# The smaller weight chunk first in six-feature groups, and weight rounding six chunks ahead at one norm

**Trace summary.** How to read it: one execution, slowest core, us unless ns; L and a number is a source line. 1 busy time by engine, 2 the same in 40 slices (tenths; PEclk the granted TensorE clock), 3 DMA queues, 4 the chain that set the end, 5 groups by cost and what they waited for, 6 DMA issues and landing times.

```text
span 1688.8 us, 22701 instructions
## 1 busy us (share of the span) xinstructions
PE 1671.8 (99%) x8664; PEld 1378.6 (82%) x8664; DVE 971.8 (58%) x1682; ACT 716.8 (42%) x1219; POOL 713.4 (42%) x336
## 2 busy tenths in 40 slices
PE   9999999999999999999999999999999999999999
PEld 7887888888888788789888888889766888888887
DVE  4777899677966759433451351558774326217235
ACT  3433254244244755434332342476864333333332
POOL 4433202403303132534485485554721254844845
PEclk9999999999999999999999999999999999999999
DMA  9522235454545468314413414132201251342331
GB/s 254 102 76 86 64 117 161 125 152 125 169 123 159 131 229 291 100 62 125 142 46 113 149 40 148 38 100 73 76 1 38 75 162 62 88 149 63 93 125 56
DMA packets 241898, 189.61 MB, mean 112 GB/s; under 512 B 40576, under 2 KB 198912, under 8 KB 241792
## 3 DMA queue, kind: packets, MB, share of 16 engines
q1 hardware_dynamic: 239920, 182.79, 35.8%
q10 hardware_dynamic: 1872, 5.37, 0.9%
HBM read 168.73 MB, written 19.40 MB: 111 GB/s over the span
## 4 chain that ended last, share of the span: by engine, by line
PE 87%; DVE 7%; ACT 2%; issue 2%; POOL 1%; DMA 0%; DVEq 0%; ACTq 0%; POOLq 0%
PE ps L422 15%; PE ps L423 14%; PE ps L424 14%; PE ps L450 6%; PE ps L452 6%; PE ps L451 6%; PE ps L667 4%; PE ps L670 4%; PE ps L669 4%; PE ps L544 1%; PE ps L545 1%; PE ps L546 1%; PE ps L1106 1%; PE ps L1136 1%; DVE x_rows L2137 1%
## 5 line engine op out<-in xcount | busy, mean ns | idle before, releaser
L1333 POOL TENSOR_TENSOR w_lo<-w_raw,w_hi 128x1024 fp32r<-128x1024 f32 (+2 forms) x220 | 533.4, 2440 | 873.6 <-ACT w_hi L1514 831.0
L422 PE MATMUL ps<-a_hi,w_hi 128*128 128x512 f32 (+1 forms) x1184 | 442.1, 373 | 0.0
L423 PE MATMUL ps<-a_lo,w_hi 128*128 128x512 f32 (+1 forms) x1184 | 440.4, 372 | 0.0
L424 PE MATMUL ps<-a_hi,w_lo 128*128 128x512 f32 (+1 forms) x1184 | 440.4, 372 | 0.0
L1514 ACT ACTIVATE w_hi<-w_raw 128x1024 fp32r<-128x1024 f32 (+3 forms) x259 | 259.4, 1022 | 124.7 <-DMA w_raw<-in_ffn_w_gate_up_dram 42.9
L422 PEld LDWEIGHTS ps<-a_hi,w_hi 128*128 128x128 f32 x1184 | 223.0, 188 | 40.4 <-issue 1.9
L424 PEld LDWEIGHTS ps<-a_hi,w_lo 128*128 128x128 f32 x1184 | 223.0, 188 | 38.5
L423 PEld LDWEIGHTS ps<-a_lo,w_hi 128*128 128x128 f32 x1184 | 223.1, 188 | 38.3
L2709 DVE TENSOR_TENSOR ev<-ps,xh 128x512 f32<-128x512 f32 x44 | 30.4, 691 | 294.2 <-PE ps L424 250.3
L1333 POOL TENSOR_TENSOR side_lo<-side_raw,w_hi 128x1024 fp32r<-128x1024 f32 (+1 forms) x60 | 132.0, 2234 | 27.5 <-ACT w_hi L1514 27.5
L2651 DVE TENSOR_TENSOR x_rows<-x_rows,ps 128x512 f32<-128x512 f32 x96 | 64.2, 686 | 105.0 <-PE ps L670 104.7
(11 more groups left out here) (393 smaller groups left out, 2792.3 us busy)
## 6 DMA issues: line engine op xcount, KB each, us to landing
w_raw<-in_ffn_w_gate_up_dram SPq DMA_DIRECT2D x88, 512.0 KB, 3.8
w_raw<-in_w_up_dram SPq DMA_DIRECT2D x44, 512.0 KB, 4.0
w_raw<-in_w_in_dram SPq DMA_DIRECT2D x20, 512.0 KB, 4.6
w_raw<-in_w_down_dram SPq DMA_DIRECT2D x20, 512.0 KB, 3.8
side_raw<-in_ffn_w_down_dram SPq DMA_DIRECT2D x20, 512.0 KB, 5.7
w_raw<-in_ffn_w_down_dram SPq DMA_DIRECT2D x20, 512.0 KB, 3.3
s_records<-stage SPq DMA_DIRECT2D x16, 544.0 KB, 5.3
w_raw<-in_ssm_w_glu_dram SPq DMA_DIRECT2D x16, 512.0 KB, 4.6
```

The costliest lines, as they stand in the source:

```text
L422: pe.matmul(bank, wh, xh_, start=first, stop=False)
L423: pe.matmul(bank, wh, xl_, start=False, stop=False)
L424: return pe.matmul(bank, wl, xh_, start=False, stop=last)
L1333: pool.tensor_tensor(lo, raw, w_hi[:, n % RING, 0:w].bitcast(F), ALU.subtract).then_inc(lo_made, 1)
```

**Timings so far.**

| what | value |
|---|---|
| time, median of 3 | 1690.87 us |
| profiled execution, its own time | 1690.65 us |
| span of that execution | 1688.8 us |
| TensorE (PE) busy | 1671.8 us (99%) |
| weight load (PEld) busy | 1378.6 us (82%) |
| VectorE (DVE) busy | 971.8 us (58%) |
| ScalarE (ACT) busy | 716.8 us (42%) |
| GpSimd (POOL) busy | 713.4 us (42%) |
| granted TensorE clock, core mean | 1.0 |
| TensorE's longest waits for GpSimd's `side_lo` | 1.0 us, once |

**Task.**

```python
D_MODEL, SEQ = 1024, 512
D_FF_2 = -(-8 * D_MODEL // (3 * 256)) * 256           # 2816 = 22 features of 128

def rms_norm(x, gain):
    xf = x.astype(jnp.float32)
    y = xf * lax.rsqrt(jnp.mean(xf * xf, axis=-1, keepdims=True) + EPS)
    return (y * gain.astype(jnp.float32)).astype(x.dtype)

def swiglu_ffn(h, w_gate_up, w_down):
    gate, up = jnp.split(h @ w_gate_up, 2, axis=-1)
    return (jax.nn.silu(gate) * up) @ w_down

# second_block, layer 0: x = x + s5_mixer(...); x = x + swiglu_ffn(rms_norm(x, ...), ...)
# layer 1:  kv from rms_norm(x, kv_in_norm) @ w_kv_a, q from rms_norm(x, mix_norm) @ w_q_a,
#           x = x + attention @ w_o; x = x + swiglu_ffn(rms_norm(x, ...), ...)
```

**Modification.** In the six-feature groups the first chunk of each block product takes one pair of features and the second takes two (before: two, then one). Groups of eight keep two and two. Beside it, ACT makes weights' high parts up to six chunks ahead, not four, before it starts the norm "mla".

```diff
 def fast_rows(stage, g, w, f0, f1, base, turn=None):
-    kns = (2, (f1 - f0) // 2 - 2)
+    kns = ((f1 - f0) // 2 - 2, 2)

     def rows(q, i, half):
-        return w[(f0 + 4 * i) * P:(f0 + 4 * i + 2 * kns[i]) * P, half * HALF:half * HALF + HALF]\
+        return w[(f0 + 2 * i * kns[0]) * P:(f0 + 2 * i * kns[0] + 2 * kns[i]) * P, half * HALF:half * HALF + HALF]\
             .rearrange("(k q p) c -> q p k c", q=2, p=P)[q]
 ...
-                        ah, al = (a[:, 2 * i + kk, BLOCKS[block], x] for a in (hs_hi, hs_lo))
+                        ah, al = (a[:, i * kns[0] + kk, BLOCKS[block], x] for a in (hs_hi, hs_lo))
 ...
-                        pe.wait_ge(lo_ready, base + 3 * (2 * i + kns[i] - 1) + ready)
+                        pe.wait_ge(lo_ready, base + 3 * (i * kns[0] + kns[i] - 1) + ready)
 ...
-def rms_and_split(stage, added, ready, dst, chunks=0):
+def rms_and_split(stage, added, ready, dst, chunks=0, lead=LEAD):

-    ahead(chunks_at[added(0)])
+    make(chunks_at[added(0)] + lead)
     root_table()
 ...
-rms_and_split("mla", added, bank_ready(added), to_a, chunks_at[("kv_a", 0)])
+rms_and_split("mla", added, bank_ready(added), to_a, chunks_at[("kv_a", 0)], RING)
```

**Forecast.** It took TensorE, 99% busy, as the bound, so only waits count: 1690.9 - 1.5 + 0.9 = 1690.3 us. It predicted 1690.2 us, range 1689.1 to 1691.6 us, no change by the 0.2% bound (0.94).

**Outcome.** The edit hardly moved the run time (+0.16%).

The changed kernel takes 1693.72 us (median of 22 runs, 1693.36 to 1694.38) against 1690.95 us before (22 runs): 2.77 us more, a ratio of 1.0016 with a 95% interval of 1.001 to 1.0022. It is slower, by less than 0.2%, and outside the range of the prediction.

What follows compares the result with a forecast made beforehand.

Steps and rivals of the forecast that it cites:

- the collision at m1: First product m1, both six-feature groups: GpSimd's later low parts overlap VectorE's step; 0.3 to 1.4 and up to 1.0 us lost.
- the gain at m4: Group ahead of the attention layer: weights rounded six chunks ahead remove m4's first matmul's 1.03 us wait for GpSimd.
- TensorE bounds the kernel, and only its waits count: Where the change acts: TensorE is busy 99% of the span, so only its few waits can be won or added.
- The two waits of 0.26 and 0.25 us before m3 go: Before m3, two groups: m5's first tile closes 0.68 us sooner, so TensorE's waits of 0.26 and 0.25 us should go.
- TensorE comes to the third pair 1.36 us sooner, just in time: In m1: last pair reached after six matmuls, 1.36 us, instead of twelve, at 1083.45; its low part ends at 1083.37.
- ACT isn't held up by the two chunks ahead: Before the attention layer's norm: ACT idles 5.30 us, so rounding two more chunks doesn't push the norm.
- strongest way to slower: Both collisions cost their full 1.4 us and ACT begins the norm over 2 us late: about 1693.5 us.

**Why the prediction was wrong.**

The main cause of the 2.77 us: in both six-feature groups the low part of m1's third pair, a VectorE step of 0.42 us, begins while GpSimd is in an instruction of 1024 columns, the low part of m2's second chunk. The step takes 2.24 and 1.87 us, and TensorE stands for 1.73 us each time, 3.46 us together. With that GpSimd instruction cut to 64 columns in both groups the kernel took 1690.32 us instead of 1693.72 us, and the step took 0.41 and 0.42 us again.

The prediction added up to 0.6 us less than before; two terms of its sum failed, the collision at m1 (by 2.6 us) and the gain at m4 (by 1.0 us), both to the slower side.

- **TensorE bounds the kernel, and only its waits count: right.** Its busy time hardly moved (1671.8 to 1672.4 us), and the sum of its waits, +2.96 us, accounts for the 2.77 us.
- **The two waits of 0.26 and 0.25 us before m3 go: right.** Neither is in the changed kernel, nor in the kernel with the order of the chunks alone changed; with the old order and the high parts six ahead the first is there again, 0.26 us. The reason given, that TensorE waited until VectorE had read m5's first tile, isn't shown: the profile names no releaser there.
- **GpSimd's late low parts hold up the VectorE step that m1 waits for, at 0.9 us in all: right in its mechanism, mis-sized.** This is the step that failed most. The prediction put it at 0.3 to 1.4 us in the first group and up to 1.0 us in the second; it costs 1.73 and 1.73 us. It had GpSimd's last low part end about 2 us later. GpSimd did start 2.0 us later (1080.93 us, less the 0.48 us by which this run was late anyway, against 1078.47 us), since it now waits for VectorE's sums, which are wider; the last wide one ahead of it is itself blocked by GpSimd: 3.42 us, where 512 columns had taken 1.78 us. But the two low parts then took 4.47 us instead of 3.74 us, so the end came 2.7 us later. The first of them, 512 columns, took 2.14 us where it had taken 1.28 us: a VectorE sum of 1024 columns, from 1080.70 to 1081.91 us, ran when it began. Two microseconds alone would have cost about 1.0 us in each group (1084.2 + 0.48 us for GpSimd's end, 0.28 us more for the step's, 0.14 us for TensorE's next start: 1085.1 us, against 1084.09 us, where the sixth matmul is listed to end; my estimate); the other 0.7 us make it 1.73 us. Nor is the second group milder: there the step began at 1659.14 us, and GpSimd was at work on the wide low part to 1660.73 us.
- **TensorE comes to the third pair 1.36 us sooner, just in time: right but for 0.28 us.** With the GpSimd instruction cut short no wait is listed in the first group and 0.28 us in the second.
- **The wait of 1.03 us at m4 is a clean gain: wrong.** The wait goes, but GpSimd's low parts, made without a pause, now run when VectorE scales the first normed tile: 2.19 us instead of 0.75 us, and TensorE waits 1.04 us one step earlier, before the transposes. With the low parts of m4's two chunks cut to 64 columns the kernel took 1692.58 us, 1.1 us less. The prediction named this kind of collision at m1 and didn't look for it here.
- **ACT isn't held up by the two chunks ahead: right, and closer than it looked.** ACT had idled 5.30 us there; in the changed kernel it had 0.24 us to spare before the norm's first square.

With the two terms as measured, 1690.95 - 0.51 - 1.03 + 1.04 + 3.46 gives 1693.9 us, against 1693.72 us. The two halves of the change pull apart: the order of the chunks alone took 1695.11 us, the high parts six ahead alone 1690.24 us.

The prediction's strongest way to slower, 1693.5 us, comes near the measured time partly by luck: it had the collisions at 1.4 us each, too low, and a norm begun over 2 us late because ACT was held, which didn't happen.

The Trainium skill's page "SBUF — State Buffer", section "SBUF: two separate sides", says that VectorE and GpSimd share one pair of SBUF ports under an exclusive lock: a VectorE instruction with two SBUF inputs, or in a mode that uses both ports, and a GpSimd instruction don't share, and whichever comes second waits for the whole of the other. By that rule the low part of 0.42 us, begun inside a GpSimd instruction, can't end before it. The trace agrees, with ends 0.28 us after GpSimd's in both groups (1085.68 after 1085.40, 1661.01 after 1660.73 us). The scaling has one tensor input. The Trainium skill's page "VectorE: DVE Perf Modes", section "Mode 2×_2P — use both read ports for one tensor", says that a float32 tensor_scalar from SBUF to SBUF takes both read ports. The trace agrees: 1024 columns in 0.75 us, against 1.22 us for a sum of two tensors, and 2.19 us beside GpSimd.

**What to carry to other kernels.**

When a change lengthens or moves a GpSimd instruction, look up which VectorE steps between SBUF tiles would begin inside it, and count each as ending just after GpSimd does; what matters then is the end of the GpSimd instruction, followed through every step that releases it, not its added length. A wait that is won by letting GpSimd run on without a pause is a gain only if no such VectorE step of the critical path lies in the former pause. Putting the short instruction of a pair last where a critical step follows it is worth a try: the old order did so, though no run here tests that alone.

**What the runs showed of the hardware.**

Which of the two instructions is listed as starting 0.03 or 0.04 us sooner didn't tell here which engine waits. With the order of the chunks changed alone, VectorE's scaling of a normed tile was listed from 1105.52 us and GpSimd's low part from 1105.55 us; GpSimd took its usual 1.29 us (to 1106.84 us) and VectorE 1.87 us, to 1107.39 us. In the changed kernel VectorE's sum of 1024 columns was listed from 1075.61 us and GpSimd's low part from 1075.65 us, as close; there the sum took its usual 1.23 us, and GpSimd 3.44 us, where such a low part took 2.37 us at 1083.03 us.

A blocked instruction had two thirds of its usual time or more still ahead of it when GpSimd ended: the step of 0.42 us ended 0.28 us after, the scaling of 0.75 us 0.54 us after, the sum of 1.23 us 1.1 us after. VectorE's additions from PSUM into the rows, which have one SBUF input, took 0.69 us each in the middle of GpSimd's ten low parts, as before.
